# Linear attention's history summed as decayed keys times inputs, with the gate sums in 16-bit halves

## The diff under test

History tiles no longer project values. For each block of four tiles the kernel forms M = inputs transposed times decayed keys (8 groups of up to 4 matmuls, one for each 128 input channels), added up in float32 in SBUF by DVE; after the last history tile M, split into a high and a low bfloat16 half, is multiplied once by the value weight. The inputs are loaded a second time with rows on the partitions (`xk`). The gate projection is one bfloat16 matmul whose 128 rows hold high and low halves of both operands; the gates are split into two halves, and a gate sum is two matmuls, plus two with a matrix of one constant for the running sum of all later tiles, which POOL now keeps. The gate of tile i+1 is computed during tile i. A cache unit's scores and products are parted by other matmuls; ten units stay in the GLA stage (three of them in the history, where nine stood), six are worked in the merge. Sample states have two buffers, the merge's weight two instead of three, and the second branch of the samples' columns is projected at the end of the merge.

```diff
+                khatH = T(st, "khatH", (128, 2, 4, 512), BF16)
+                wv = T(st, "wv", (128, 8, 1024), BF16); wq = T(st, "wq", (128, 8, 512), BF16)
+                AT = T(st, "AT", (128, 4, 128), BF16); Eb = T(st, "Eb", (128, 512), BF16)
...
+        STATE_AT = {10 + (b * 36) // 16: b for b in range(16)}
+        UNIT_LIST = [14, 26, 38, 48, 50, 53, 55, 57, 60, 62]
+        UNIT_AT = {i: b for b, i in enumerate(UNIT_LIST)}
+        NGU = len(UNIT_LIST)
...
+            def run_sum(i):
+
+                pool.wait_ge(spb_ok, i)
+                if i == 0:
+                    q.tensor_copy(Rs, spb[:, 0, :]).then_inc(*radd_ok.tick(i))
+                else:
+                    pool.wait_ge(rsum_ok, i - 1)
+                    q.tensor_tensor(Rs, Rs, spb[:, i % 2, :], op=ALU.add).then_inc(*radd_ok.tick(i))
+                pool.wait_ge(radd_ok, i)
+                if i >= 2:
+                    pool.wait_ge(FULL, ("um1", i - 1))
+                q.tensor_copy(RH[i % 2][:, 0, :], Rs).then_inc(*rhi_ok.tick(i))
+                pool.wait_ge(rhi_ok, i)
+                q.tensor_tensor(RH[i % 2][:, 1, :], Rs, RH[i % 2][:, 0, :], op=ALU.subtract).then_inc(*rsum_ok.tick(i))
...
-                t_.matmul(ps[:, 0:512], glrT[0:32, j * 128:(j + 1) * 128], wgk[0:32, :], start=True, stop=True).then_inc(*PS.full(("gk", i)))
+                ps = PS.take(pe, ("gk", i), PRH if i != "s" and i < F0 else PR)
+                t_.matmul(ps[:, 0:512], glrH[:, j * 128:(j + 1) * 128], wgkH, start=True, stop=True).then_inc(*PS.full(("gk", i)))
...
+            def suffix(i):
+
+                pe.wait_ge(splo_ok, i)
+                ps = PS.take(pe, ("um1", i), PRH)
+                t_.matmul(ps[:, 0:512], um[:, 1, :], spH[:, i % 2, 0, :], start=True, stop=False)
+                ins = t_.matmul(ps[:, 0:512], um[:, 1, :], spH[:, i % 2, 1, :], start=False, stop=i == 0)
+                if i:
+                    pe.wait_ge(rsum_ok, i - 1)
+                    for x in range(2):
+                        ins = t_.matmul(ps[:, 0:512], umj, RH[(i - 1) % 2][:, x, :], start=False, stop=x == 1)
+                ins.then_inc(*PS.full(("um1", i)))
...
-                t_.matmul(ps[:, 0:512], um[:, 4 if i != "s" and i < F0 else 2 * ku + 1, :], spb[:, b, :], start=True, stop=True).then_inc(*PS.full(("um1", i)))
+                t_.matmul(ps[:, 0:512], um[:, ku + 1, :], sp_[:, 0, :], start=True, stop=False)
+                t_.matmul(ps[:, 0:512], um[:, ku + 1, :], sp_[:, 1, :], start=False, stop=True).then_inc(*PS.full(("um1", i)))
...
-                        ins = t_.matmul(ps[:, e * 256:(e + 1) * 256], khat[:, i % 2, h * 128:(h + 1) * 128], vb[:, i % 2, h * 256:(h + 1) * 256],
-                                        start=i >= F0 or i == 0 and e == 0, stop=i >= F0 or i == F0 - 1 and e == 1)
...
+            def moment(c, j):
+
+                pe.wait_ge(DONE, ("k", last_tile(c))); pe.wait_ge(xg_in[tbuf(c)], ("t", c))
+                rows_ = xT[:, tbuf(c)].rearrange("p k t -> p (k t)")
+                ps = PS.take(pe, ("M", c, j), PRH if c < 11 else PR)
+                own = tiles_of(c)
+                for i in own:
+                    p = gate_part(i)
+                    ins = t_.matmul(ps[:, 0:512], rows_[:, p * 1024 + j * 128:p * 1024 + (j + 1) * 128], khatH[:, c % 2, p, :], start=i == own[0], stop=i == own[-1])
+                ins.then_inc(*PS.full(("M", c, j)))
+
+            def first_state():
+
+                pe.wait_ge(gwv_in, 0)
+                for hp in range(2):
+                    ps = PS.take(pe, ("kvh", hp), PR)
+                    for e in range(2):
+                        h = hp * 2 + e
+                        for j in range(8):
+                            pe.wait_ge(mlo_ok, j)
+                            for x in range(2):
+                                ins = t_.matmul(ps[:, e * 256:(e + 1) * 256], Mhl[x][j][:, h * 128:(h + 1) * 128], wv[:, j, h * 256:(h + 1) * 256],
+                                                start=j == 0 and x == 0, stop=j == 7 and x == 1)
+                    ins.then_inc(*PS.full(("kvh", hp)))
...
-                gate(i)
-                value(i)
...
+                if i + 1 < NTL:
+                    gate(i + 1)
+                if i < F0:
+                    c = gate_block(i) - 1
+                    n = i - 4 * c - 3
+                    if c >= 0:
+                        moment(c, 2 * n)
+                    suffix(i)
+                    if i in UNIT_AT:
+                        unit_scores(pe, UNIT_AT[i], PR)
+                    k_proj(i)
+                    if c >= 0:
+                        moment(c, 2 * n + 1)
+                elif i == F0:
+                    decays(i)
+                    for j in range(4):
+                        moment(11, j)
+                    value(i)
+                    for j in range(4, 8):
+                        moment(11, j)
+                    q_proj(i); k_proj(i); turn_out("s")
+                else:
+                    decays(i); value(i)
+                    if i in UNIT_AT:
+                        unit_scores(pe, UNIT_AT[i], PR)
                     turn_qk(p)
-                if i - 2 >= F0:
-                    turn_out(i - 2)
-                if pf:
+                    if i - 2 >= F0:
+                        turn_out(i - 2)
                     own_scores(p)
-                decays(i)
-                if full(i):
                     q_proj(i)
-                if pf:
-                    outputs(p)
-                if p >= 0:
-                    state(p)
-                k_proj(i)
-                if next_block(i) is not None and i != PREP_AT:
-                    low_rank(next_block(i))
-                if i == PREP_AT:
-                    pe.wait_ge(cau_in, 0)
-                    low_rank("s"); gate("s"); value("s"); decays("s"); q_proj("s"); k_proj("s")
-                    turn_qk("s"); own_scores("s")
-                    pl = outputs("s")
-                    low_rank(next_block(i))
+                    if i == F0 + 1:
+                        first_state(); k_proj(i)
...
+                a.activation(sph_of(i)[:, 0, :], e_, AF.Ln, bias=1.0)
+                a.activation(e_, e_, AF.Ln, bias=1.0).then_inc(*spb_ok.tick(i))
...
+            def gate(i):
+                dve.wait_ge(spb_ok, i)
+                v.tensor_tensor(sph_of(i)[:, 1, :], spb_of(i), sph_of(i)[:, 0, :], op=ALU.subtract).then_inc(*splo_ok.tick(i))
...
-            def row(i):
-
-                dve.wait_ge(spb_ok, i)
-                if i == 0:
-                    v.memset(spb[0:1, 0, :], 0.0).then_inc(*row_ok.tick(i))
-                else:
-                    dve.wait_ge(DONE, ("um1", i - 1))
-                    v.tensor_copy(spb[0:1, i % 2, :], car[0:1, :]).then_inc(*row_ok.tick(i))
-
-            def carry(i):
-                key = ("um1", i)
-                dve.wait_ge(ebx_ok, i); dve.wait_ge(sv_ok, i); dve.wait_ge(row_ok, i)
-                v.scalar_tensor_tensor(car[0:1, :], PS[key][0:1, :], -16.0, sv[0:1, i % 2, :], op0=ALU.mult, op1=ALU.add).then_inc(*PS.done(key))
-                dve.wait_ge(DONE, key)
...
+            def moment(c, j):
+                key = ("M", c, j)
+                dve.wait_ge(FULL, key)
+                if c == 0:
+                    v.tensor_copy(Mf[j], PS[key]).then_inc(*PS.done(key))
+                    return
+                dve.wait_ge(DONE, ("M", c - 1, j))
+                v.tensor_tensor(Mf[j], Mf[j], PS[key], op=ALU.add).then_inc(*PS.done(key))
+
+            def moment_low(j):
+                dve.wait_ge(mhi_ok, j)
+                v.tensor_tensor(Mhl[1][j], Mf[j], Mhl[0][j], op=ALU.subtract).then_inc(*mlo_ok.tick(j))
...
+        OG_UNIT = {(1, 0): NGU}; OG_END = {(1, 4): NGU}
+        MUNIT = {(0, 0): 11, (1, 2): 12, (3, 0): 13, (4, 2): 14, (6, 0): 15}
...
+                if (f, c) in MUNIT_END:
+                    unit_products(pe, MUNIT_END[f, c], ALL8)
+                if (f, c) in MUNIT:
+                    unit_scores(pe, MUNIT[f, c], ALL8)
```

More of the change, by code:

```diff
@@ L897, in sp_gla, with unit_scores @@
             sp.wait_ge(DONE, ("kv", NTL - 1, 1))
             q.dma_start(out=gsp_o, in_=Sst[:].rearrange("p h v -> p (h v)")).then_inc(*gsp_out.tick(0, 16))
+        def unit_scores(pe, b, ring):
+            t_ = pe.i
+            m = 0 if b <= NGU else 1
+            pe.wait_ge(qb_ok, b)
+            for si, blks in enumerate(SEGS):
+                ps = PS.take(pe, ("ss", b, si), ring)
+                pe.wait_ge(ka_in if si == 0 else kb_in, b)
+                for bi, blk in enumerate(blks):
+                    if blk < 13:
+                        kk = (kvKA[m] if si == 0 else kvKB)[:, :, bi * 128:(bi + 1) * 128]
+                        g = BLK_G[blk]
+                    else:
+                        g = blk - 13
+                        kk = KB[g][:, :, 0:128]
+                    for qd in range(2):
+                        for a in range(2):
```

(174 more changed lines are left out.)

742 lines of the change are left out of this document (378 added, 364 removed).

## The computation

```python
gq, gk, gv, gg, g_lr, dq, dk, dv, gate_a, gate_b = jnp.split(x @ w_in, SPLIT_AT, axis=-1)
logd = jax.nn.log_sigmoid(g_lr @ w_gk_b + b_gk) / 16.0       # rank 16 -> 512
b = jnp.cumsum(logd)                                         # within a chunk
o = einsum('bhtk,bhkv->bhtv', qb * exp(b), S) + einsum('bhts,bhsv->bhtv', A, vb)
S = exp(b_last)[..., None] * S + einsum('bhsk,bhsv->bhkv', kb * exp(b_last - b), vb)
...
yb = dilated_attention(qs, keys, vals, offs, q_block)        # samples read key and value caches
m = sigmoid(gate_a) * ya + sigmoid(gate_b) * yb
x = layer_norm(ALPHA * x + m @ w_out, ln1_g, ln1_b)          # then the ConvFFN and the rest
```

## The kernel as it stood

| | before |
|---|---|
| time, median of 3 | 2495.95 us (2488.25 to 2531.42) |
| the profiled execution, slowest core | 2489.7 us span |
| PE busy | 2184.9 us (88%) |
| DVE, ACT, POOL busy | 1282.6, 928.0, 221.6 us |
| DMA | 220.12 MB, mean 88 GB/s |
| chain that ended last | PE 73%, DVE 10%, issue 7%, ACT 5%, DMA 4% |

### One profiled run, no edit

One profiled execution on the slowest core, in us unless ns is written; L12 is line 12 of the kernel. 1 busy time (PEld: TensorE's weight loads), 2 busy tenths in 40 slices (PEclk: granted clock), 3 DMA queues, 4 the chain that ended last, 5 costly groups with the idle time before them and its releaser, 6 DMA issues.

```text
span 2489.7 us, 45408 instructions; the slowest of 8 cores (2469.8 to 2489.7 us)
## 1 busy us (share of the span) xinstructions
PE 2184.9 (88%) x16596; PEld 1162.9 (47%) x16596; DVE 1282.6 (52%) x2387; ACT 928.0 (37%) x1686; POOL 221.6 (9%) x236
## 2 busy tenths in 40 slices
PE   4788887887999999998888889999669999969996
PEld 2555565654444444444454544444334444424442
DVE  2567577775233333332433343333856666637775
ACT  1234233222333333333545443221335555514443
POOL 1000000001000000000000000000320000013332
PEclk9999898998998999998989889999989999979998
DMA  8654625214857675665446335110444212172221
GB/s 139 130 113 110 125 60 109 51 33 79 130 126 143 127 134 115 132 118 91 73 67 100 56 79 87 35 31 1 169 134 82 42 35 35 28 147 73 74 78 47
DMA packets 69804, 220.12 MB, mean 88 GB/s; under 512 B 8498, under 2 KB 31666, under 8 KB 60244
## 3 DMA queue, kind: packets, MB, share of 16 engines
q0 software_dynamic: 33872, 137.48, 34.2%
q1 hardware_dynamic: 35716, 79.74, 9.3%
HBM read 314.96 MB, written 39.70 MB: 142 GB/s over the span
## 4 chain that ended last, share of the span: by engine, by line
PE 73%; DVE 10%; issue 7%; ACT 5%; DMA 4%; DVEq 0%; POOL 0%; ACTq 0%; POOLq 0%; SPq 0%
PE ps L923 16%; PE ps L1711 13%; PE ps L1488 8%; PE ps L1859 6%; PE ps L503 4%; PE ps L496 3%; PE ps L930 3%; PE ps L1890 3%; PE ps L1476 2%; PE ps L943 2%; DVE sb_rtmp L691 2%; ACT sb_P L641 2%; DVE sb_rtmp L692 2%; DMA sb_smp<-pt 2%; PE ps L514 1%
## 5 line engine op out<-in xcount | busy, mean ns | idle before, releaser
L1711 PE MATMUL ps<-sb_xT,sb_r 128*128 128x512 bf16 x1408 | 308.8, 380 | 0.0
L923 PE MATMUL ps<-sb_r,sb_xT 128*128 128x512 bf16 x1008 | 266.4, 425 | 0.6 <-DVE sb_attnT L1405 0.6
L496 PE MATMUL ps<-sb_xa,sb_aw 128*128 128x256 bf16 (+1 forms) x2048 | 227.7, 270 | 30.1 <-DMA sb_xa<-xa 24.0
L496 PEld LDWEIGHTS ps<-sb_xa,sb_aw 128*128 128x128 bf16 x2048 | 188.0, 99 | 66.4 <-issue 37.9
L1711 PEld LDWEIGHTS ps<-sb_xT,sb_r 128*128 128x128 bf16 x1408 | 137.3, 98 | 161.9 <-issue 1.7
L923 PEld LDWEIGHTS ps<-sb_r,sb_xT 128*128 128x128 bf16 x1008 | 102.8, 107 | 193.0 <-issue 110.5
L503 PE MATMUL ps<-sb_aw,sb_xa 128*128 128x512 bf16 x576 | 138.5, 384 | 26.2 <-DVE sb_rtmp L692 26.0
L691 DVE TENSOR_TENSOR sb_rtmp<-ps,sb_tab 128x512 f32<-128x512 f32 (+1 forms) x128 | 83.6, 653 | 98.6 <-PE ps L496 77.7
L1288 DVE CAST sb_vb<-ps 128x512 bf16<-128x512 f32 x64 | 44.3, 692 | 152.7 <-PE ps L923 152.7
L1488 PE MATMUL ps<-sb_xT,sb_wm 128*128 128x512 bf16 x512 | 120.9, 379 | 0.0
L1777 DVE SCALAR_TENSOR_TENSOR sb_cacc<-sb_attnT,sb_cw,sb_cacc 128x512 f32<-128x512 f32 x88 | 66.2, 752 | 104.2 <-ACT sb_cacc L1748 104.2
(11 more groups left out here) (272 smaller groups left out, 3668.3 us busy)
## 6 DMA issues: line engine op xcount, KB each, us to landing
sb_xT<-xg POOLq DMA_DIRECT2D x16, 1024.0 KB, 12.3
sb_kvKA<-ka POOLq DMA_DIRECT2D x16, 1024.0 KB, 10.8
sb_kvVA<-va POOLq DMA_DIRECT2D x16, 1024.0 KB, 16.3
sb_r<-wu POOLq DMA_DIRECT2D x22, 512.0 KB, 5.3
sb_xa<-xa POOLq DMA_DIRECT2D x8, 1280.0 KB, 13.1
sb_kvKB<-kb POOLq DMA_DIRECT2D x16, 640.0 KB, 20.4
sb_kvVB<-vb POOLq DMA_DIRECT2D x16, 640.0 KB, 23.3
sb_aw<-wdil POOLq DMA_DIRECT2D x9, 1024.0 KB, 26.3
```

The source lines that it names most:

```text
L496: ins = t_.matmul(ps[:, a * 256:a * 256 + n], w[0][:, k, (2 * qd + a) * 128:(2 * qd + a + 1) * 128], src(k), start=k == 0, stop=k == 7)
L923: ins = t_.matmul(ps[:, 0:512], x_of(i, k), w(k), start=k == 0, stop=k == 7)
L1711: ins = t_.matmul(ps[:, 0:n], wu[:, f % 2, k, col:col + 128], xcols(k, c)[:, 0:n], start=k == 0, stop=k == 7)
```

## On the chip

Run time went down by 7.0%.

The changed kernel takes 2317.76 us (median of 4, 2316.25 to 2318.95). Its ratio to the kernel before is 0.9303, 95% interval 0.9287 to 0.9319: of about 2491 us it saves 174. The forecast was 2285 us in a range of 2240 to 2350.

The account below looks back on a forecast made before the run. PE was taken to bound the GLA stage, so work leaving PE leaves the time: about 221 us less on PE, with 15 us set against it for POOL and the loads, was given as 2285 us, between 2240 and 2350.

Parts of the forecast that it names:

- the split of the cache units: GLA stage: splitting units removes most of 21 us of waits, about what start, value-weight product and merge unit loads add.
- 15 us to POOL and the loads: History: likely cost of POOL's serial running sum and inputs loaded twice, 15 us, up to 80 if loads set the pace.
- their change at 73 us: 65 gate projections: PE time falls from 87.9 us to 65 x 0.236 = 15, minus 73.
- counted as neutral: Six cache units moved to the merge: they cost PE the same there.
- the 14 us forecast there: Sums over later gates, history tiles: from 67.3 us to about 53, four matmuls of 0.236 us each, giving back 14 us.
- the 11 us forecast: Gate sums of the 17 last tiles: 11 us given back.
- the 221 us: Whole kernel: PE has about 221 us less work.
- 133, 73, 25, nothing and 10: PE terms: values and state less moments (194, 28, 89); gates 73; sums 14 + 11; no clock term; value-weight product costs 10.
- 780 for 545: History's 46 tiles: 780 us if POOL's steps and waits took 17 us a tile, instead of about 545.
- the 2680 us: Kernel's end if POOL set the history's pace at 17 us a tile: near 2680 us.
- The POOL step: History: POOL's running sum takes three steps of 512 columns, 3.5 us, under PE's 6 a tile but serial.
- The doubled loads of inputs: History: each block loads inputs twice, about 4.9 MB in 24 us, 200 GB/s, more than this stage moved.

## Looking back

### Why the prediction was right, and where it was wrong

**The direction and the mechanism were right.** It was said that PE bounds the linear attention stage and that what leaves PE leaves the time. PE's busy time fell by 209.2 us (221 forecast) and the kernel by 174 us (211 forecast, 2285 us; measured 2317.76, within 2240 to 2350). With 16 matmuls of 512 columns put back into each of 46 history tiles of the changed kernel, and nothing else, it took 151 to 155 us more, where the matmuls themselves cost 159.

**The main cause of the gain** is this removed work of PE, 195.1 us of it in the history stage (the 47 tiles that only build up the state): no value projections (8 moment matmuls a tile, inputs times decayed keys, in place of 16 and of the 4 state matmuls), cheaper gate projections, and six cache units (one sample's attention over its cache) moved to the merge, where they cost 23.1 us again. Most of it turns into time only together with one thing that the forecast passed over: the gate of a tile is projected a tile ahead. In the kernel before, cutting the value work alone to the moments' count of matmuls took 89.9 us from PE and only 53 us from the time, since the decay sums (the matmuls that add up the gates) then waited 40.7 us, in 36 tiles, for the gate's way over ACT and DVE. In the changed kernel, moving the gate back into its own tile cost about 130 us, with 104.7 us of waits in 47 tiles, and left 54 us of the gain (2430.6 us for 2484.4, on cores 4 to 7). The value matmuls had been work and cover at once.

**Step that failed: the waits come out even.** The forecast let the split of the cache units (21 us of waits) pay for the start and the other new waits, and gave 15 us to POOL and the loads. The 21 us did go: in the changed kernel no wait stands ahead of a unit's products. But PE's idle time over the kernel grew by 34.3 us instead, and in the history by 45.2 (29.0 to 74.2). The largest single waits are 15.6 us at the start, before the first gate, then about 14 us behind the low-rank projections, and 23 us around the sample states (12.3 + 7.6 + 3.4), which now stand between tiles of 4.5 us where tiles of 7.6 or 8.5 us had stood (gate to gate, in the timelines of both kernels). These are not separate debts: with another order of the gates, which took some 11 of the 14 us away, the kernel's ratio to the one before was 0.9298 beside 0.9303, no gain that shows, and with 11 us taken from the start the history was only some 3 us shorter. The chain of work that ended last in the history passes twice through a store and the load behind it into the same buffer of a sample state:

```profile
868.83 12.59 DMA gss<-sb_wgf
881.48 11.33 DMA sb_wgf<-st
...
933.80 13.03 DMA gss<-sb_wgf
946.89 10.44 DMA sb_wgf<-st
```

They are not what most of the waits hang on: with the 16 matmuls more in each tile, which leave 3.5 us more for them, PE still idled 72.8 us in the history, the waits behind the low-rank projections were as long as before, and of those around the sample states only the 12.3 us fell, to 7.5. So most of the idle time is steps in series with PE, for which it stands still whatever the length of the tiles; which of them is the next limit was not isolated.

**Step mis-sized: prices by a group's busy time.** The gates were priced at 87.9/65 = 1.35 us each and their change at 73 us; the change made alone, with the gates in bfloat16, gave 53 us, of 62.1 us less on PE. The price is too high for two reasons that the timeline of the kernel before shows. The busy time of neighbours overlaps, but by little: a gate of 1.12 us has the next matmul behind it after 1.05. And 13 of the 16 gates that stand behind a cache unit took 1.9 to 2.1 us, since they ran at the lower clock. The cache units were counted as neutral, and they were: a unit's 144 small matmuls take some 3.9 us from start to start (1.75 for the scores, 2.1 for the products), and the merge's 23.1 us more of PE for six of them agree with it. The decay sums of the history gave nothing: four bfloat16 matmuls at 0.216 us are 0.86 us, and so was one float32 sum from start to start; the 14 us forecast there did not come. Those of the 17 output tiles gave more than the 11 us forecast: from start to start 1.06 us a tile for 2.66, 27 us.

**Step put at nothing: the time at the lower clock.** Where the granted clock is below 1, a part of PE's busy time is only slowness. Busy time times what the granted clock lacks of 1 (0.92 and 0.90 in the two stages before, 0.91 and 0.97 after) was 39 us in the history and 28 in the output tiles of the kernel before, and is 26 and 7 in the changed kernel. So an estimated 34 us of PE's 209.2 is not removed work but work at a higher clock, 21 of them in the output tiles. In the kernel before, most of the slow stretches stand behind cache units (start, us, engine, what); first behind a unit, then in the next tile:

```profile
800.76 2.07 PE L930 MATMUL ps<-sb_wgk,sb_glrT 32*128 32x512 f32 x2
802.76 6.00 PE L923 MATMUL ps<-sb_r,sb_xT 128*128 128x512 bf16 x16
811.71 1.12 PE L930 MATMUL ps<-sb_wgk,sb_glrT 32*128 32x512 f32 x2
812.76 3.63 PE L923 MATMUL ps<-sb_r,sb_xT 128*128 128x512 bf16 x16
```

In the changed kernel a unit's scores and products are parted, and none of the nine gates that follow a unit's products directly took more than 0.38 us, the time of one at full clock; here one and the moments behind it:

```profile
840.54 0.38 PE L1100 MATMUL ps<-sb_r 128*128 128x512 bf16 x1
840.76 1.02 PE L1183 MATMUL ps<-sb_khatH,sb_xT 128*128 128x512 bf16 x4
```

Behind one of the nine the moments were slow (1.85 us). With the gates alone in bfloat16 and the units as before, 11 of the 16 gates behind a unit were still slow (0.60 us for 0.38), so it isn't their float32 that makes them slow. That the parting of the units does it is argued, not shown: no run left the units whole in the changed kernel.

**Near by luck: the 221 us.** An estimate from start to start at full clock, in both timelines, gives for the 209.2 us: values and state matmuls less moments 2.16 us in 46 tiles, 99; gates 65 times 0.83, 54; sums of the output tiles 27; the clock 34; less 7 for the product with the value weight: 207. The forecast had 133, 73, 25, nothing and 10. Its prices, means over fast and slow stretches, were too high by 48 us in all, and the clock that it left out made 34 of them good. The last step does not add up either: 221 less 15 is 206 us, so 2290, where 2285 was given; and 235 us more (780 for 545) on either kernel's time is not the 2680 us that were named for a slow POOL.

**The POOL step was right.** The three steps of the running sum were put at 3.5 us and took 3.4; the forecast's way to a slower kernel, POOL at 17 us a tile, was not met: no wait of PE named it, and it was idle for 130.6 us waiting for the gates. The doubled loads of inputs were no limit in the changed kernel either: the history moved 155 GB/s, and no wait of PE there names such a load. Nor did they cost what was set aside for them: with 16 matmuls more in each tile the same loads passed at 111 GB/s, and PE idled as long.

### What to carry to other kernels

When a block of matmuls is to be removed, look at what runs on the other engines while it runs: the chain that starts ahead of it and is waited for behind it becomes visible once the block is shorter. Take the chain out of the way first (start it one tile earlier, with a second buffer), then count the saving. Price a group of matmuls from its start to the start of the next group, in a stretch at full clock, and count the time at the lower clock as a term of its own: a mean over a whole stage mixes the two.

### What the runs showed of the hardware that had not been expected

A stretch at the lower clock can cost as much as the wait ahead of it. In the changed kernel, behind a wait of 1.69 us (start, us, engine, what, idle before):

```profile
817.03 0.59 PE L1100 MATMUL ps<-sb_r 128*128 128x512 bf16 x1 [1.69 <-DVE sb_onT L1546]
817.41 1.91 PE L1183 MATMUL ps<-sb_khatH,sb_xT 128*128 128x512 bf16 x4
819.12 0.63 PE L1111 MATMUL ps<-sb_spH,sb_r 128*128 128x512 bf16 x1
```

Four moments took 1.91 us, and elsewhere 1.03. The granted clock of that stretch and of the next, in the columns of the windows above:

```profile
817.10:820.50 3.40, 3.40 (x9) 1.27 (x10) 1.21 (x3) 1.75 (x3) 0.63 (x1) 0.53 1.06 267
820.60:827.00 6.40, 6.40 (x31) 2.91 (x30) 3.85 (x5) 2.83 (x5) 3.72 (x4) 1.00 0.77 186
```

That is the lower of the two levels, 1.2 GHz, then 2.4 GHz again; the stretch gave away about as much as the wait before it. The Trainium skill ("TensorE: Matmul & The Clock Gate", section What's actually happening) has the same two levels and says that activity releases the throttle. The levels agree here: from the first of the four moments to the next group it is 1.71 us in the slow stretch and, in the lines below, 0.86. The wait alone does not settle it: the same wait, as long, was followed by no slow stretch 36 us later,

```profile
853.38 0.38 PE L1100 MATMUL ps<-sb_r 128*128 128x512 bf16 x1 [1.69 <-DVE sb_onT L1546]
853.59 1.02 PE L1183 MATMUL ps<-sb_khatH,sb_xT 128*128 128x512 bf16 x4
854.45 0.38 PE L1111 MATMUL ps<-sb_spH,sb_r 128*128 128x512 bf16 x1
```

and in the kernel before, the gate at 800.76 us and the 16 value matmuls behind it ran slow (the values at a clock of 0.59, in the next tile at 1.00) with no wait of PE between them and the cache unit ahead. Over the whole history the granted clock was 0.92 before and 0.91 after, but over fewer us.

POOL's float32 add of 128x512 took 1.56 us on average, and between 1.26 and 1.75; half of a 128x1024 add in the kernel before is 1.18.
